# A two-layer decoder step on one core: sample attention in column tiles, value projections spread over its steps, and pooling with two buffers

## The chip, the core and the metric

The kernel runs on one core of a Trainium2 chip. The metric is device time in microseconds (us). TensorE multiplies (PE in the rows; PEld are its weight loads), VectorE is DVE, ScalarE is ACT, GpSimd is POOL, SyncE is SP. DVEq, ACTq and SPq are the engines' instruction streams, where semaphore and transfer-issuing instructions stand.

## The reference

Two layers; each takes 1024 prompt rows and 8 sample rows (one new token for each of 8 sequences), 1032 in all. What matters here of one layer:

```python
pv, pg, c_q, c_kv, k_r, ag, mg_pool, mg_attn = split_in(x @ w_in)
# sample attention, for each of 8 sequences with 1024 cached rows in 8 pages
s = (q_lat . past_lat + q_rope . past_rope, and the same with the new row) * SM_SCALE
p = softmax(s)                      # 8 heads x 1025 keys
o = (p[:PAST] @ past_lat + p[PAST:] @ lat) @ w_uv
# pooling: 4 groups of 128 channels, windows 2, 4, 8, 16 over v_ext = pv with its prefix
m = running_mean(v_ext, window) - v_ext
y = (m @ pool_w) * pool_scale * silu(pg)
# the merge
sub = (sigmoid(mg_pool) * (y @ pool_up) + sigmoid(mg_attn) * (o * silu(ag)) @ attn_up) @ w_out
```

## The kernel before

Tensors lie channel-major: 128 channels on the partitions, 1032 columns of rows. A projection unit (`unit`, L514) multiplies 128 output channels with 1024 input channels. Each fp32 operand is split into a high and a low part (`XH`, `XL`; `WH`, `WL`), so one k step is 3 products of 3 column thirds (344 columns each), and a full unit is 72 matmuls. Its result fills three PSUM banks; two such sets alternate (`unit_free[0]`, `unit_free[1]`). Weights come in pieces of 512 columns through a ring of four; SyncE loads them in the order of `SLABS`, GpSimd splits them (`split`, L441).

At the end of a layer's prompt attention comes **sample attention** (L765 to L791). Its query step (L766) forms the queries in latent space. Then for each sequence b: `sample_scores` (six matmuls of 512 columns, 8 output rows, and three tiny ones for the new key), VectorE's maximum (`sample_max`), ScalarE's exponential (L1031), `sample_turn` (nine transposes), a copy, `sample_values` (eight matmuls of 256 columns and one for the new row), a scaling by the reciprocal sum (L1343), and `sample_back` (two transposes). The scores of sequence b + 2 are issued between the turn and the values of b. An fp32 matmul is two records in the trace. Cache pages are loaded by SyncE (`sample_pages`, L377), 8 transfers of 320 KB for a sequence, into 4 buffers; the page numbers are read into registers first (L379). A last product with `UVF` (L789) gives `OT` its sample columns, and `s_done` lets pooling begin.

**Pooling** (L794 to L810) runs over four groups g. TensorE computes a value unit (`pv`), a gate unit (`pg`), then waits for `mix_ready` and computes the small mix unit (`pw`, 9 matmuls). ScalarE copies the values to `PVX` and forms the sigmoid of the gate (L1050). VectorE builds the window sums by doubling (L1370), scales and subtracts (L1373), splits the result into `MXH` and `MXL` (L1384, L1385), multiplies gate with sigmoid (L1388), multiplies the mix product in (L1391) and splits again (`PMH` L1394, `PML` L1395, `h_done`). `PVX`, `SGB`, `SPGB`, `MXF`, `MXH`, `MXL` exist once. ScalarE starts group g + 1 only after `h_done` of group g.

**The merge** (L816) begins when `og_done` (the split of the attention output, `OGL` at L1357) and all of `h_done` are there. ScalarE loads its gates and the layer's input embeddings after `h_done` too (L1058 to L1070); VectorE's first product there is L1409.

## Time and profile before

| | us |
|---|---|
| median of 3 runs | 2221.58 (2217.4 to 2222.84) |
| the profiled execution | 2222.26, its span 2220.4 |
| TensorE busy | 2036.7 (92%) |
| VectorE busy | 915.8 (41%) |
| GpSimd busy | 760.6 (34%) |
| ScalarE busy | 509.6 (23%) |
| TensorE's mean granted clock | 0.971 of full speed |

The busy time of TensorE counts the latency of its records, so it is no measure of a full array; what counts is the distance between the starts of records. A row of the chain tells when a piece of it starts, how long it is, and what it is; a row of the timeline has start, duration, engine, line, and the tiles written and read, with the number of records it merges.

### The profile page before, as it was taken

To read this page: it belongs to the slowest core of one execution; us is meant where nothing else is said; L and a number is where in the kernel's file an instruction comes from. 1 tells how busy PE (TensorE), PEld (TensorE's weight loads), DVE (VectorE), ACT (ScalarE), POOL (GpSimd) and SP (SyncE) were. 2 spreads that over 40 slices of the span, in tenths; PEclk is the share of its full clock that TensorE was granted. 3 is DMA by queue.
4 is the path that set the end of the run, shared out by engine and by line. 5 is a ranking of instruction groups with operands and counts; after the bars stand their busy time and mean duration, and the time that the engine had idled before them with its cause. 6 is when DMAs were issued, how large, how long until landed. Compare 5 with 4: busy or idle time off the path is not lost.

```text
span 2220.4 us, 33806 instructions
## 1 busy us (share of the span) xinstructions
PE 2036.7 (92%) x12406; PEld 1844.7 (83%) x12406; DVE 915.8 (41%) x1488; ACT 509.6 (23%) x899; POOL 760.6 (34%) x761
## 2 busy tenths in 40 slices
PE   2998999989998999999869989999999999999995
PEld 1997888872598999999869879888527989999994
DVE  7244566652255111421355445666423531142216
ACT  3123444441101100200132244444211110020002
POOL 5332334420044333443343334334201433334434
PEclk9999999999999999999979999999999999999997
DMA  3114112336112221111111231104450122211111
GB/s 117 58 44 157 31 49 63 102 107 235 61 43 82 76 64 52 48 45 52 43 35 44 70 117 62 52 31 135 162 190 27 46 92 73 64 46 45 53 61 77
DMA packets 90955, 167.08 MB, mean 75 GB/s; under 512 B 11640, under 2 KB 36488, under 8 KB 90414
## 3 DMA queue, kind: packets, MB, share of 16 engines
q1 hardware_dynamic: 74244, 135.43, 19.6%
q10 hardware_dynamic: 16572, 29.89, 3.6%
q8 instruction: 76, 1.25, 0.2%
q14 instruction: 63, 0.52, 0.1%
HBM read 141.74 MB, written 24.00 MB: 75 GB/s over the span
## 4 chain that ended last, share of the span: by engine, by line
PE 75%; DVE 10%; issue 7%; ACT 6%; ACTq 1%; DMA 1%; POOL 1%; DVEq 0%; SPq 0%; POOLq 0%
PE PS L525 57%; PE PS L546 4%; DVE MX L1291 3%; PE PS L616 3%; PE PS L646 3%; ACT PB L1019 2%; ACT PTH L862 2%; PE PS L603 2%; PE PS L619 1%; PE PS L671 1%; DVE PS L1290 1%; PE PS L579 1%; DVE STAT L1119 1%; ACT FST L862 1%; PE PS L568 1%
## 5 line engine op out<-in xcount | busy, mean ns | idle before, releaser
L448 POOL CAST WH<-RAW 128x512 fp32r<-128x512 f32 (+3 forms) x296 | 192.0, 649 | 1023.5 <-DMA RAW<-in_wstream 1023.5
L450 POOL TENSOR_TENSOR WL<-RAW,WH 128x512 fp32r<-128x512 f32 (+3 forms) x296 | 386.9, 1307 | 23.9
L525 PE MATMUL PS<-XH,WH 128*128 128x344 f32 x1632 | 351.6, 324 | 9.0 <-DVEq L1389 5.5
L525 PE MATMUL PS<-XL,WH 128*128 128x344 f32 x1632 | 348.7, 322 | 0.0
L525 PE MATMUL PS<-XH,WL 128*128 128x344 f32 x1632 | 348.3, 322 | 0.0
L525 PEld LDWEIGHTS PS<-XH,WH 128*128 128x128 f32 x1632 | 275.2, 189 | 12.8 <-DVEq L1389 7.2
L525 PEld LDWEIGHTS PS<-XH,WL 128*128 128x128 f32 x1632 | 276.5, 190 | 0.0
L525 PEld LDWEIGHTS PS<-XL,WH 128*128 128x128 f32 x1632 | 275.9, 189 | 0.0
L471 POOL TENSOR_SCALAR PB<-PB,RC 128x128 f32<-128x128 f32 (+7 forms) x128 | 96.1, 750 | 332.0 <-DVE RC L1273 328.6
L546 PE MATMUL PS<-XH,WH 128*128 128x344 f32 x384 | 127.6, 332 | 30.6 <-ACT FST L862 30.6
L1019 ACT ACTIVATE PB<-PS,NB 128x128 f32<-128x128 f32 (+7 forms) x128 | 95.0, 742 | 188.6 <-DVE NB L1292 187.8
L546 PE MATMUL PS<-XL,WH 128*128 128x344 f32 x384 | 124.2, 323 | 0.0
L546 PE MATMUL PS<-XH,WL 128*128 128x344 f32 x384 | 123.6, 322 | 0.0
L1413 DVE TENSOR_TENSOR SGP<-PS,SGP 128x1032 f32<-128x1032 f32 x16 | 19.7, 1233 | 246.6 <-PE PS L525 246.6
L546 PEld LDWEIGHTS PS<-XH,WH 128*128 128x128 f32 x384 | 72.6, 189 | 42.7 <-ACT FST L862 42.0
L1279 DVE TENSOR_TENSOR PTL<-PS,PTH 128x512 fp32r<-128x512 f32 (+3 forms) x128 | 75.7, 592 | 70.7 <-ACT PTH L862 69.7
L1291 DVE TENSOR_REDUCE MX<-PS 128x1 f32<-128x128 f32 (+7 forms) x128 | 97.0, 758 | 4.4
L458 POOL TENSOR_TENSOR HT<-HT,GB 128x1024 f32<-128x1024 f32 (+1 forms) x27 | 70.2, 2614 | 75.1 <-ACT HT L875 63.4
L862 ACT ACTIVATE PTH<-PS 128x512 fp32r<-128x512 f32 (+1 forms) x192 | 86.9, 488 | 34.0 <-PE PS L579 33.4
L1443 DVE TENSOR_TENSOR MR<-PS,MR 128x1032 f32 x16 | 19.7, 1233 | 154.3 <-PE PS L525 154.3
L568 PE MATMUL PS<-KH,QH 128*128 128x512 f32 (+1 forms) x192 | 75.4, 393 | 8.7 <-DVEq L1252 8.7
L525 PE MATMUL PS<-MH,WH 128*128 128x344 f32 x384 | 81.3, 320 | 0.0
(213 smaller groups left out, 3567.6 us busy)
## 6 DMA issues: line engine op xcount, KB each, us to landing
RAW<-in_wstream SPq DMA_DIRECT2D x232, 256.0 KB, 2.6
PGR<-in_pages SPq DMA_DIRECT2D x96, 320.0 KB, 4.7
PGA<-in_pages SPq DMA_DIRECT2D x32, 320.0 KB, 4.9
spill_g<-FST ACTq DMA_DIRECT2D x48, 172.0 KB, 1.9
SGL<-spill_g ACTq DMA_DIRECT2D x16, 516.0 KB, 4.4
...
```

Of the source, the lines that this page charges most:

```text
L448: pool.tensor_copy(WH[:, slot, 0:size], RAW[:, slot, 0:size]).then_inc(w_high[slot], 1)
L450: pool.tensor_tensor(WL[:, slot, 0:size], RAW[:, slot, 0:size], f(WH[:, slot, 0:size]), ALU.subtract).then_inc(w_split[slot], 1)
L458: pool.tensor_tensor(HT[0:n, t, :], HT[0:n, t, :], GB[0:n, :], ALU.mult).then_inc(ht_mul, 1)
L471: pool.tensor_scalar(PB[:, n % 2, 0:keys], PB[:, n % 2, 0:keys], RC[:, n:n + 1], 1.0, ALU.mult, ALU.mult).then_inc(nm_done, 1)
L525: last = nc.tensor.matmul(PS[:, 3 * par + c, 0:CH], w[:, slot, at], x(k)[:, c * CH:(c + 1) * CH], start=(k == 0 and n == 0), stop=(k == kt ...
L546: last = nc.tensor.matmul(PS[:, FILL_BANK, 0:CH], w[:, slot, (k % 4) * P:(k % 4 + 1) * P], x[:, k, c * CH:(c + 1) * CH], start=(step == 0) ...
L568: last = nc.tensor.matmul(score_banks(n)[:, c:c + w], q[:, h, j * P:(j + 1) * P], k[:, h, c:c + w], start=(m == 0), stop=(m == 2))
L616: nc.tensor.matmul(PS[0:N_HEADS, 3 * par + c, :], QLT[:, k, b, :], pg[:, page, KV_LORA + k * P:KV_LORA + (k + 1) * P], start=(k == 0), sto ...
L862: return nc.scalar.activation(dst, src, ACT.Copy)
L1019: nc.scalar.activation(PB[:, n % 2, 0:keys], score_banks(n)[:, 0:keys], ACT.Exp, bias=NB[:, n:n + 1], scale=SCALE, accum_out=SUM[:, n:n + ...
L1279: v.tensor_tensor(PTL[:, 0:w, c0:c0 + P], PS[:, 6, 0:w * P].rearrange("p (k c) -> p k c", c=P), f(PTH[:, 0:w, c0:c0 + P]), ALU.subtract).t ...
L1291: own(v.tensor_reduce(MX[:, n:n + 1], row[:, 0:(j + 1) * P], AX_X, ALU.max))
```

## The change

- **Sample attention.** The scores of one sequence are laid out over four groups of 32 partitions (`ROWS`), two pages each: 12 matmuls of 256 columns, each writing one group of 32 output rows (8 of them used). The exponential covers 257 columns on 128 partitions, each group with its own maximum. Two transposes turn it. Values are 8 matmuls of 256 columns, again one group of 32 rows each. The new row is added by VectorE from `LATB`, a copy on all partitions. The four groups are joined once for all sequences: maxima and sums are turned (`mg_done`), weights are formed (`dw_ready`, `ww_ready`, `wn_ready`, `selw_ready`) and 16 matmuls apply them (`olt_done`). Sequences are no longer interleaved; each is finished before the next.
- **Value projections.** The four `pv` units leave the pooling loop. Their 288 matmuls are issued by `pv_fill` one by one: 24 after the query step, then 12, 8 and 13 in each sequence, after its scores, turn and values. They use two PSUM banks in turn; ScalarE evacuates each third (`pvx_evac`).
- **Pages.** Three buffers in place of four, and two transfers for each page: 512 columns on 128 partitions and 128 columns on 32. SyncE's order of pages and weight slabs changes; the `UKT` load waits for the last prompt scores.
- **Pooling.** `SGB`, `SPGB`, `MXF`, `MXH` are doubled, `PVX` and `STT` hold all four groups. The order of units is `POOL_ORDER`. The copies `MXH` and `PMH` move from VectorE to ScalarE, the subtraction `OGL` to GpSimd. The first gate unit lies inside the joining step. In the merge, TensorE waits for `h_done` only before the pool product.

```diff
+ROWS = 32
+BUFS = 3
...
+POOL_ORDER = (("pg", 0), ("pg", 1), ("pw", 0), ("pg", 2), ("pw", 1), ("pg", 3), ("pw", 2), ("pw", 3))
...
- + [x for g in range(4) for x in (("pv", g, KD, 2, 1), ("pg", g, KD, 2, 1), ("pw", g, 1, 1, 1))]
+ + [("pv", g, KD, 2, 0) for g in range(4)]
+ + [(n, g, *(((KD, 2) if n == "pg" else (1, 1))), 1) for n, g in POOL_ORDER]
...
+PV_BANKS, PV_STEP = (2, 5), (12, 8, 13)
+PV_FIRST = 24
+def pv_part(b, part):
+    lo = PV_FIRST + sum(PV_STEP) * b + sum(PV_STEP[:part])
+    return lo, lo + PV_STEP[part]
...
+            if b >= BUFS:
+                sp.wait_ge(so, DEC * l + b - BUFS + 1)
+                sp.sem_inc(spare, 1)
             for g, page in enumerate(ids):
-                sp.dma_start(pages_of(b)[:, g, :],
-                             pages[bass.ds(l * N_PHYS + page, 1)].rearrange("a p c -> (a p) c")
+                src = pages[bass.ds(l * N_PHYS + page, 1)].rearrange("a p c -> (a p) c")
+                sp.dma_start(PAGES[b % BUFS][:, g, 0:2 * KV_LORA], src[:, 0:2 * KV_LORA]).then_inc(pg_in[b % BUFS], 16)
+                sp.dma_start(PAGES[b % BUFS][0:QK_ROPE, g, 2 * KV_LORA:], src[0:QK_ROPE, 2 * KV_LORA:]
+                             ).then_inc(pg_in[b % BUFS], 16)
...
         products(sp, l, B_F + 5 * (PAIRS - 1) + 2)
         sp.sem_inc(spare, 1)
         sample_pages(0)
...
+        sample_pages(1)
         slab(l, B_H)
         sp.wait_ge(sc_done, 16 * (PAIRS * l + PAIRS))
         sp.sem_inc(spare, 1)
-        sample_pages(1)
+        sp.dma_start(UKT[:], ukt[bass.ds(l, 1)].rearrange("a d h c -> (a d) h c")).then_inc(uk_in, 16)
+        sp.wait_ge(lat_out[0], 160 * l + 160 + 1)
+        sp.sem_inc(spare, 1)
+        sp.dma_start(LATB[:], lat_s[bass.ds(l, 1)].rearrange("a b o c -> a (b o c)").to_broadcast([P, DEC * KV_LORA])
+                     ).then_inc(aux_in, 16)
+        sample_pages(2)
         slab(l, B_H + 1)
         sp.wait_ge(ot_free, PAIRS * l + PAIRS)
         sp.sem_inc(spare, 1)
-        for b in range(2, DEC):
+        sp.dma_start(UVF[:], uvf[bass.ds(l, 1)].rearrange("a p k n -> (a p) k n")).then_inc(aux_in, 16)
+        sp.dma_start(STR[:], state[bass.ds(l, 1)].rearrange("a b r c -> (a b r) c")).then_inc(str_in, 16)
+        sample_pages(3)
+        slab(l, B_H + 2)
+        for b in range(4, 7):
             sample_pages(b)
-        sp.wait_ge(s_done, l + 1)
-        sp.dma_start(STR[:], state[bass.ds(l, 1)].rearrange("a b r c -> (a b r) c")).then_inc(str_in, 16)
-        for s in range(B_H + 2, B_M):
+        slab(l, B_H + 3)
+        sample_pages(7)
+        for s in range(B_H + 4, B_M):
...
+            m = s - slab_of("pg", 2)
+            if 0 <= m < PAIRS:
+                pool.wait_ge(og_high, PAIRS * l + m + 1)
+                pool.sem_inc(spare, 1)
+                pool.tensor_tensor(OGL[:, m, :], OT[:, m, :], f(OGH[:, m, :]), ALU.subtract).then_inc(og_done, 1)
...
+    def pv_fill(l, span):
+        for n in range(*span):
+            chunk, step = divmod(n, 24)
+            g, c = divmod(chunk, 3)
+            k, (w, x) = step // 3, ((WH, XH), (WH, XL), (WL, XH))[step % 3]
+            slot, q = piece_of(l, B_H + g, k // 4)
+            if step == 0 and chunk >= 2:
+                pe.wait_ge(pvx_free, 12 * l + chunk - 1)
+            if c == 0 and step % 12 == 0:
+                pe.wait_ge(w_split[slot], q + 1)
+            last = nc.tensor.matmul(PS[:, PV_BANKS[chunk % 2], 0:CH], w[:, slot, (k % 4) * P:(k % 4 + 1) * P],
+                                    x[:, k, c * CH:(c + 1) * CH], start=(step == 0), stop=(step == 23))
+            if c == 2 and step % 12 == 11:
+                last.then_inc(w_used[slot], 1)
+            elif step == 23:
+                last.then_inc(pv_filled, 1)
     def sample_scores(l, b):
-        par, buf, pg = b % 2, b % BUFS, pages_of(b)
-        pe.wait_ge(pg_in[buf], 128 * ((DEC // BUFS) * l + b // BUFS + 1))
+        par, pg = b % 2, PAGES[b % BUFS]
+        pe.wait_ge(pg_in[b % BUFS], 256 * (uses(l, b) + 1))
         if b >= 2:
             pe.wait_ge(sex, DEC * l + b - 1)
...
+        pe.sem_inc(spare, 1)
+        for k in range(KC + 1):
+            for c in range(4):
+                page = slice(2 * c, 2 * c + 2)
+                lhs = QLT[:, k, b, :] if k < KC else QRO[:, b, :]
+                lo = KV_LORA + k * P
+                rhs = pg[:, page, lo:lo + P] if k < KC else pg[0:QK_ROPE, page, lo:lo + P]
+                nc.tensor.matmul(PS[c * ROWS:(c + 1) * ROWS, par, 0:2 * PAGE], lhs, rhs, start=(k == 0), stop=(k == KC))
         for k in range(KC):
...
                          start=False, stop=True).then_inc(ssc, 1)
...
+        for p in range(2):
+            last = nc.tensor.transpose(PS[:, 6 + par, p * P:(p + 1) * P], PSS[:, par, p * P:(p + 1) * P], IDENT[:])
+        last.then_inc(spt, 1)
     def sample_values(l, b):
-        par = b % 2
+        par, pg = b % 2, PAGES[b % BUFS]
         pe.wait_ge(ptt, DEC * l + b + 1)
...
+        for p in range(2):
+            for c in range(4):
+                last = nc.tensor.matmul(PS[c * ROWS:(c + 1) * ROWS, 6 + par, 2 * P:2 * P + KV_LORA],
+                                        PTT[:, par, p * P + c * ROWS:p * P + (c + 1) * ROWS],
+                                        pg[:, 2 * c + p, 0:KV_LORA], start=(p == 0), stop=(p == 1))
+        last.then_inc(so, 1)
...
+        pv_fill(l, (0, PV_FIRST))
         pe.wait_ge(ql_ready, l + 1)
...
         for b in range(DEC):
+            sample_scores(l, b)
+            pv_fill(l, pv_part(b, 0))
+            if b == 0:
+                pe.wait_ge(ot_free, PAIRS * l + PAIRS)
             sample_turn(l, b)
...
+            pv_fill(l, pv_part(b, 1))
             sample_values(l, b)
...
+            if b == 2:
+                pe.wait_ge(str_in, 16 * l + 16)
+                pe.sem_inc(spare, 1)
+                for g in range(4):
+                    last = nc.tensor.transpose(PS[:, 4, g * DEC * POOL_BUF:(g + 1) * DEC * POOL_BUF],
+                                               STR[:, g * P:(g + 1) * P], IDENT[0:DEC * POOL_BUF, 0:DEC * POOL_BUF])
+                last.then_inc(st_done, 1)
+            pv_fill(l, pv_part(b, 2))
+        pe.wait_ge(o_norm, DEC * l + DEC - 1)
+        pe.sem_inc(spare, 1)
+        nc.tensor.transpose(PS[0:DEC, 6, 0:P], MXA[:], IDENT[:])
+        nc.tensor.transpose(PS[0:DEC, 6, P:2 * P], SUA[:], IDENT[:]).then_inc(mg_done, 1)
+        pe.wait_ge(pvx_free, 12 * (l + 1))
+        pe.wait_ge(st_evac, l + 1)
+        def gate_unit(g):
+            unit(l, slab_of("pg", g), rows(XH), rows(XL))
+        def mix_unit(g):
+            pe.wait_ge(mix_ready, 4 * l + g + 1)
+            unit(l, slab_of("pw", g), lambda k: MXH[:, g % 2, :], lambda k: MXL[:, g % 2, :])
+        gate_unit(0)
+        pe.wait_ge(wn_ready, l + 1)
+        pe.sem_inc(spare, 1)
+        nc.tensor.transpose(PS[:, 6, 2 * P:2 * P + DEC], WS[:], IDENT[0:DEC, 0:DEC]).then_inc(wn_done, 1)
+        pe.wait_ge(o_norm, DEC * l + DEC)
+        pe.wait_ge(selw_ready, l + 1)
+        for b in range(DEC):
+            for k in range(KC):
+                at = (k * DEC + b) * N_HEADS
+                last = nc.tensor.matmul(PS[:, 7, at:at + N_HEADS], OLS[:, b, k * P:(k + 1) * P], SELW[:, b, :],
+                                        start=True, stop=True)
+        last.then_inc(olt_done, 1)
+        for g in range(4):
+            last = nc.tensor.transpose(PS[0:23, 6, g * P:(g + 1) * P], PVX[:, g, PAD + T - 23:PAD + T], IDENT[:])
+        last.then_inc(pvt_done, 1)
+        pe.wait_ge(aux_in, 32 * l + 32)
+        pe.wait_ge(olt, l + 1)
...
         last.then_inc(os_done, 1)
-        pe.wait_ge(s_done, l + 1)
+        gate_unit(1)
         for g in range(4):
...
+            mix_unit(g)
+            if g + 2 < 4:
+                gate_unit(g + 2)
         pe.wait_ge(og_done, PAIRS * (l + 1))
-        pe.sem_inc(spare, 1)
-        pe.wait_ge(h_done, 4 * l + 4)
         pe.sem_inc(spare, 1)
         with pe.Fori(0, KD // 2) as i:
             for c in range(0, 6, 3):
                 unit(l, B_M + c, rows(OGH), rows(OGL), i, 6)
                 unit(l, B_M + c + 1, rows(XH), rows(XL), i, 6)
+                pe.wait_ge(h_done, 4 * l + 4)
...
+        def pvx_evac(q):
+            g, c = divmod(q, 3)
+            if c == 2:
+                products(act, l, B_H + g)
+            else:
+                act.wait_ge(pv_filled, 8 * l + 2 * g + c + 1)
+            copy(PVX[:, g, PAD + c * CH:PAD + (c + 1) * CH], PS[:, PV_BANKS[q % 2], 0:CH]).then_inc(pvx_free, 1)
+        act.wait_ge(ot_free, PAIRS * l + PAIRS)
+        for q in pv_ended(-1):
+            pvx_evac(q)
         for b in range(DEC):
             par = b % 2
             act.wait_ge(smx, DEC * l + b + 1)
             if b >= 2:
...
+                act.wait_ge(o_norm, DEC * l + b - 1)
+            nc.scalar.activation(PSS[:, par, :], PS[:, par, 0:2 * PAGE + 1], ACT.Exp, bias=NBS[:, b:b + 1], scale=SCALE,
+                                 accum_out=SUA[:, b:b + 1]).then_inc(sex, 1)
+            if b == 3:
+                act.wait_ge(st_done, l + 1)
+                copy(STT[:].rearrange("p g r -> p (g r)"), PS[:, 4, 0:4 * DEC * POOL_BUF]).then_inc(st_evac, 1)
+            for q in pv_ended(b):
+                pvx_evac(q)
+        act.wait_ge(dw_ready, l + 1)
+        nc.scalar.activation(WW[:], DW[:], ACT.Exp, scale=SCALE).then_inc(ww_ready, 1)
+        def pool_gate(g):
+            s = slab_of("pg", g)
             products(act, l, s)
...
+            if g >= 2:
+                was = slab_of("pg", g - 2)
+                act.wait_ge(unit_free[par_of(was)], q_of(l, was) + 2)
+            nc.scalar.activation(thirds(SGB[:, g % 2, :]), bank_set(par_of(s)), ACT.Sigmoid).then_inc(sg_ready, 1)
+        def mix_copy(g):
+            act.wait_ge(mix_done, 4 * l + g + 1)
+            if g >= 2:
+                products(act, l, slab_of("pw", g - 2))
+            copy(MXH[:, g % 2, :], MXF[:, g % 2, :]).then_inc(mix_high, 1)
+        def product_copy(g):
+            act.wait_ge(ph_ready, 4 * l + g + 1)
+            copy(PMH[:, g, :], SPGB[:, g % 2, :]).then_inc(pm_high, 1)
+        pool_gate(0)
+        act.wait_ge(pvt_done, l + 1)
+        copy(PVO[:], PS[0:23, 6, :]).then_inc(pvt_evac, 1)
...
+        act.wait_ge(s_done, l + 1)
+        for m in range(PAIRS):
+            copy(OGH[:, m, :], OT[:, m, :]).then_inc(og_high, 1)
+        mix_copy(0)
+        for g in range(4):
+            if g < 3:
+                pool_gate(g + 1)
+                mix_copy(g + 1)
+            product_copy(g)
...
+        for b in range(DEC):
             par = b % 2
             dve.wait_ge(ssc, DEC * l + b + 1)
...
+            v.memset(PS[ROWS:2 * ROWS, par, 2 * PAGE:2 * PAGE + 1], MASKED)
+            own(v.memset(PS[2 * ROWS:P, par, 2 * PAGE:2 * PAGE + 1], MASKED))
+            own(v.tensor_reduce(MXA[:, b:b + 1], PS[:, par, 0:2 * PAGE + 1], AX_X, ALU.max))
+            v.tensor_scalar(NBS[:, b:b + 1], MXA[:, b:b + 1], -SCALE, None, ALU.mult).then_inc(smx, 1)
+            dve.wait_ge(spt, DEC * l + b + 1)
+            v.tensor_copy(PTT[:, par, :], PS[:, 6 + par, 0:2 * P]).then_inc(ptt, 1)
+            dve.wait_ge(so, DEC * l + b + 1)
+            if b == 0:
+                dve.wait_ge(aux_in, 32 * l + 32)
+            v.scalar_tensor_tensor(out=OLS[:, b, :], in0=LATB[:, b, :], scalar=PSS[:, par, 2 * PAGE:2 * PAGE + 1],
+                                   in1=PS[:, 6 + par, 2 * P:2 * P + KV_LORA], op0=ALU.mult, op1=ALU.add
+                                   ).then_inc(o_norm, 1)
+        groups = [slice(c * ROWS, (c + 1) * ROWS) for c in range(4)]
+        dve.wait_ge(mg_done, l + 1)
...
+        last.then_inc(dw_ready, 1)
+        dve.wait_ge(ww_ready, l + 1)
...
+        last.then_inc(wn_ready, 1)
+        dve.wait_ge(wn_done, l + 1)
...
+            last = v.tensor_scalar(SELW[:, b, :], SEL[:], WNS[:, b:b + 1], None, ALU.mult)
+        last.then_inc(selw_ready, 1)
...
+        dve.wait_ge(s_done, l + 1)
+        for b in range(2):
+            dve.wait_ge(fill_out[b], 192 * l + 192 + 1)
+        def mixed(g, window):
+            if g >= 2:
+                products(dve, l, slab_of("pw", g - 2))
+            have, width = PVX[:, g, :], 1
+            dst = MXF[:, g % 2, :]
...
+        def gated(g):
+            par = par_of(slab_of("pg", g))
             dve.wait_ge(sg_ready, 8 * l + 4 + g + 1)
...
+            own(v.tensor_tensor(thirds(SPGB[:, g % 2, :]), bank_set(par), thirds(SGB[:, g % 2, :]), ALU.mult))
             dve.sem_inc(unit_free[par], 1)
-            own(v.tensor_copy(PMH[:, g, :], SPGB[:]))
-            v.tensor_tensor(PML[:, g, :], SPGB[:], f(PMH[:, g, :]), ALU.subtract).then_inc(h_done, 1)
+        def mix_low(g):
+            dve.wait_ge(mix_high, 4 * l + g + 1)
+            v.tensor_tensor(MXL[:, g % 2, :], MXF[:, g % 2, :], f(MXH[:, g % 2, :]), ALU.subtract).then_inc(mix_ready, 1)
+        def mixed_product(g):
+            s = slab_of("pw", g)
+            par = par_of(s)
+            products(dve, l, s)
+            v.scalar_tensor_tensor(out=thirds(SPGB[:, g % 2, :]), in0=bank_set(par),
+                                   scalar=GL[:, KQ + KC + g:KQ + KC + g + 1], in1=thirds(SPGB[:, g % 2, :]),
+                                   op0=ALU.mult, op1=ALU.mult).then_inc(ph_ready, 1)
+            dve.wait_ge(ph_ready, 4 * l + g + 1)
+            dve.sem_inc(unit_free[par], 1)
+            dve.wait_ge(pm_high, 4 * l + g + 1)
+            if g == 3:
+                dve.wait_ge(pvo_out, 32 * l + 32)
+            v.tensor_tensor(PML[:, g, :], SPGB[:, g % 2, :], f(PMH[:, g, :]), ALU.subtract).then_inc(h_done, 1)
+        mixed(0, POOL_WINDOWS[0])
+        gated(0)
+        mix_low(0)
+        for g in range(4):
+            if g < 3:
+                mixed(g + 1, POOL_WINDOWS[g + 1])
+                gated(g + 1)
+                mix_low(g + 1)
+            mixed_product(g)
         own.end()
```

## Rows read from the trace of the kernel before

**Rows 1.** Windows, layer 0: busy times of the engines, clock, DMA share, GB/s

```profile
core 0: us, PE busy (x) PEld busy (x) DVE busy (x) ACT busy (x) POOL busy (x), PEclk, DMA share, GB/s
492.34:594.36 102.02, 96.20 (x424) 31.06 (x425) 21.52 (x66) 10.06 (x18) 3.69 (x4) 0.95 0.51 176
594.36:703.25 108.89, 100.53 (x620) 98.84 (x621) 60.51 (x63) 14.61 (x21) 43.30 (x40) 0.97 0.15 44
```

**Rows 2.** The chain that ended last: start, us, what; both layers

```profile
492.34 3.68 PE PS L768 x32
...
524.89 1.81 PE PS L616 x4
...
535.96 1.81 PE PS L616 x4
...
591.84 1.97 PE PS L789 x16
...
594.36 13.15 PE PS L525 x72
...
607.62 11.41 PE PS L525 x72
...
1581.50 3.68 PE PS L768 x32
...
1792.03 388.75 PE PS L525 x2448
```

**Rows 3.** Windows of two short stretches of sample attention, layer 0

```profile
497.00:502.00 5.00, 4.72 (x6) 0.47 (x6) 0.14 (x2) 0.00 (x0) 2.65 (x4) 0.50 0.50 164
524.00:535.00 11.00, 10.77 (x47) 3.19 (x47) 2.24 (x7) 1.20 (x2) 0.00 (x0) 1.00 0.70 240
```

**Rows 4.** Timeline of one sequence, layer 0: weight loads of transposes; value matmuls

```profile
513.35 0.57 PEld L635 LDWEIGHTS PS<-IDENT,PSS 8*128 8x128 f32 x8
...
519.79 3.62 PE L646 MATMUL PS<-PGA,PTT 128*8 128x256 f32 x16
```

**Rows 5.** Groups by form, prompt attention: count, busy us, mean ns, idle before

```profile
L485 POOL TENSOR_TENSOR QL<-QRAW,QH 128x1032 fp32r<-128x1032 f32 x3 | 7.2, 2414 | 0.0
...
L1019 ACT ACTIVATE PB<-PS,NB 128x256 f32<-128x256 f32 x7 | 3.3, 475 | 10.1 <-DVE NB L1292 10.1
L1291 DVE TENSOR_REDUCE MX<-PS 128x1 f32<-128x256 f32 x7 | 3.0, 425 | 0.2
```

**Rows 6.** Groups by form, sample attention and pooling of layer 0

```profile
L646 PE MATMUL PS<-PGR,PTT 128*8 128x256 f32 x96 | 21.7, 379 | 0.5 <-DVE PTT L1334 0.5
...
L1394 DVE CAST PMH<-SPGB 128x1032 fp32r<-128x1032 f32 x4 | 5.5, 1382 | 0.6 <-DVE SPGB L1391 0.2
...
L1388 DVE TENSOR_TENSOR SPGB<-PS,SGB 128x1032 f32<-128x1032 f32 x4 | 4.9, 1232 | 10.5 <-ACT SGB L1050 10.5
L1357 DVE TENSOR_TENSOR OGL<-OT,OGH 128x1032 fp32r<-128x1032 f32 x4 | 4.7, 1231 | 1.0 <-ACT OGH L862 1.0
...
L1050 ACT ACTIVATE SGB<-PS 128x1032 f32<-128x1032 f32 x4 | 4.1, 1032 | 39.9 <-PE PS L525 39.9
...
L1384 DVE CAST MXH<-MXF 128x1032 fp32r<-128x1032 f32 x4 | 3.8, 945 | 0.1
...
L1320 DVE TENSOR_SCALAR SS<-SS 8x1 f32<-8x1 f32 x8 | 1.1, 142 | 0.3
```

**Rows 7.** Timeline of SyncE: page transfers of sequences 2, 3 and 7, layer 0

```profile
499.20 0.86 SPq L384 DMA_DIRECT2D PGR<-in_pages  x2
...
508.06 0.86 SPq L384 DMA_DIRECT2D PGR<-in_pages  x2
...
557.48 4.00 SPq L384 DMA_DIRECT2D PGR<-in_pages  x8
```

**Rows 8.** Timeline at the start of the merge, layer 0

```profile
703.25 1.22 PE L525 MATMUL PS<-OGH,WH 128*128 128x344 f32 x3 [4.51 <-DVE PML L1395]
...
715.12 1.23 DVE L1409 TENSOR_TENSOR SGA<-PS,SGA 128x1032 f32<-128x1032 f32 x1
...
722.48 0.63 PE L525 MATMUL PS<-PMH,WH 128*128 128x344 f32 x3
```

251 lines of the change are left out of this document (82 added, 169 removed).

## The prediction

> **What bounds the kernel now.** I read the page first (TensorE is busy for nine tenths of the span), then the chain that ended last, to see which waits lie on it, and the windows of the two stages that the diff touches. [rows 1] are those stages in layer 0: sample attention lasts 102.02 us and pooling 108.89 us, 210.9 together. [rows 2] give the same two for layer 1: from 1581.50 to 1792.03, 210.5 us. The chain runs through TensorE in both. In sample attention TensorE is itself the limit: one sequence follows another every 11.07 us (524.89 to 535.96 in [rows 2]) and TensorE is busy for 10.77 of 11.00 us, while the transfers take 0.70 of the DMA engines [rows 3]. So a sequence gets shorter only by fewer or overlapping TensorE records. In pooling TensorE needs eight units at 11.41 (72 records of 344 columns, 0.158 each, [rows 2]) and four small ones at about 1.5, 97 us in all; some 12 us of the 108.9 are waits for VectorE, the last of them the 4.51 us before the merge [rows 8].
>
> The sum is made against the profiled execution: 2222.3 us, its span 2220.4, the median of the runs 2221.58, which is the same within 0.3%. That is also about what a measurement of this kernel can tell from no change.
>
> **Part 1: where the value projections go.** They leave the pooling stage (4 x 11.41 = 45.6 us) and come back whole: 24 matmuls behind the query step (3.8 us) and 33 in each of eight sequences (33 x 0.158 = 5.2 us). TensorE saves nothing by that. What it gains is cover: the waits between scores, exponential, turn and values. I check that the cover is long enough. From scores to exponential lie two small memsets, a reduction of 257 columns (0.43), a scaling (0.14) and the exponential (0.48), with hand-overs and the read-out of the sum about 1.7 us [rows 5, 6]; 12 matmuls cover 1.9. A copy of 256 columns takes no longer than the reduction of [rows 5], and 8 matmuls cover 1.3. If this cover were gone, up to 0.5 us per sequence would come back. ScalarE's evacuations, three for every two sequences and shorter each than that exponential, lie in its idle time.
>
> **Part 2: column tiles.** Nothing in the trace has two column tiles, so this is the disputed price. Scores become 12 matmuls of 256 columns in 24 records; values 8 matmuls in 16 records. From above: one at a time, as the value records now run (16 in 3.62 us, so 0.216 each, [rows 4]): 5.2 and 3.5 us. From below: the shortest spacing of records in the trace, eight weight loads in 0.57 us, 0.071 each [rows 4]: 1.7 and 1.1 us. A matmul here is two records on the same tile, the second of which must follow the first; with records starting in order, only the second of one tile and the first of the next can overlap. That is half of the upper price, 0.108 a record: 2.6 and 1.7 us. I take it. A sequence then costs 5.2 (fill) + 2.6 + 1.7 + 0.3 (two transposes) + 0.4 (six records of the new key at 0.071) + 0.5 for seven changes between the full array and tiles (I take 0.07 each; from none to the 0.38 that one value record lasts, [rows 6]) = 10.7 us; 9.3 at the lower and 15.1 at the upper price.
>
> The Trainium skill, TensorEngine Tiling (Array Packing), Key Properties, says that different tiles can load weights and multiply in parallel, and that a change of tiling mode drains the array; no row here shows either. The Trainium skill, TensorE: Matmul & The Clock Gate, in its part on packing small matmuls, adds that matmuls start and end in program order, which is where the half overlap would come from. By the first page alone four tiles would run at once, and the sum would be that of the second rival below.
>
> **Part 3: what SyncE must issue.** Each page is now two transfers, 16 per sequence. SP loads eight page numbers and issues eight transfers in 8.86 us (499.20 to 508.06, [rows 7]), 0.52 us for each issue (eight in 4.00). Eight more make it 13.0 us a sequence, longer than TensorE's 10.7. Nothing less than that is bought by prefetch: sets 0 to 2 are there early, set 3 waits for the values of sequence 0, at 509.8. From there: 8.4 to issue set 3, 0.9 for a weight slab, 3 x 13.0 for sets 4 to 6, 0.9 for the last value slab, 13.0 for set 7, some 3 us to land: 575. TensorE would begin sequence 7 at 501.8 + 7 x 10.7 = 576.7. So SP is level with TensorE and costs nothing at this price; the fourth value slab (issued at 559, split at 563) meets a fill due at 564. Bytes are no bound: fewer of them per sequence, in much the same time as the 240 GB/s at a share of 0.70 [rows 3].
>
> **Part 4: the stage, added up for layer 0.**
> The query step starts at 492.34 and lasts 3.68 [rows 2]. The 24 fills end at 496.0 + 3.8 + 2.0. The 2.0 is clock: behind the same small matmuls the granted clock is 0.50 from 497 to 502, which is the 1.2 GHz level [rows 3]; dense fills should leave it sooner, so I take half of a stretch like that one. That is 501.8. Eight sequences at 10.7 end at 587.4. 0.7 for the last evacuation before the banks are free. The first gate unit 11.4, under which the first half of the joining step lies (about 2.2 us of small VectorE and ScalarE work, priced at nothing). Then the rest of the join, with TensorE uncovered: weights turned and eight small scalings 1.5, 32 joining records as in the query step 3.7, copy and hand-over 0.7, the last product 1.97 (16 such records in [rows 2]): 7.8. Now 607.3, plus 0.3 for the gating.
>
> From here the other three gate units and four mix units need 34.2 + 6 = 40 us of TensorE, plus 1.7 for a cold start (13.15 against 11.41, [rows 2]). VectorE is longer: its 60.51 us of the stage [rows 1] lose the three groups that move to ScalarE and GpSimd, 4.7 + 3.8 + 5.5 [rows 6], which leaves 46.5. About 4.2 of that comes after the merge may begin. The order of waits adds some 4.5: each gate product (1.23) waits for ScalarE's sigmoid (1.03), each low part for ScalarE's copy. So the merge begins 47 us later, at 654.6. GpSimd's four subtractions at 2.41 [rows 5] lie beside the gate units and cost nothing; pushed late they would delay the splits of the merge.
>
> In the merge the gate loads wait until pooling has fully ended, now about 6 us after TensorE started the merge. Today the first merge product is ready 12 us after the start (715.12 + 1.23) and wanted at 722.48 [rows 8], 6 us of slack. That slack goes and some 2 us are lost. Total 656.6 against 703.25: 46.7 us saved in a layer. Twice that, with layer 1 the same: 2222.3 - 93.4 = **2129 us**.
>
> **Rivals.**
> - Tiles one at a time. For: every record in the trace waits for its predecessor's columns. A sequence costs 15.1, the stage 35 us more: a saving of 11.5 a layer, 2199 us. Against: the array's columns are independent work. Chance 0.27.
> - All four tiles at once (what the first page says), 9.3 us a sequence. SP then sets the pace: set 7 is in at 574, the end at 583, 4.5 less a layer: 2120; if the second issue of a page costs half of the first's 0.52 us, 2106. Chance 0.17.
> - Slower: tiles one at a time, and each of the 56 changes of mode in a layer drains the array for a whole record (0.38, 0.31 more than I count): 17 us a layer beside a saving of 11.5, 2233 us. It decides from 0.2 us more a change; with overlap it would take 0.8. Against: between scores of 128 and of 32 rows, a change too, TensorE shows no more idle time than elsewhere. Chance 0.04.
> - The double buffering hides nothing, because VectorE's chain is the bound of the stretch in any order, and tiles run singly: 10 to 12 us a layer go, and the time is within 0.3%, 2220. Chance 0.04.
> - My forecast, half overlap with SP level: 0.48; its own range 2110 to 2150.
>
> **The numbers.** The overlapping cases (0.65) lie between 2105 and 2150, single tiles at 2199; both are needed for 8 in 10, so the range is 2105 to 2203. Faster takes the forecast, the full overlap and nearly all of the single tiles: 0.90. Within 0.3%: 0.05. Slower: 0.05.
>
> **What would show it.** The spacing of 256-column score records: 0.108, 0.216 or below. The period of a sequence, and what ends TensorE's idle time before scores: the pages (SP) or nothing. Sixteen page issues some 8.4 us long without gaps between sets. The stretch from the last product of the join to the merge: 47 us, VectorE nearly full. A wait before the first pool product of the merge. It goes wrong if the records of tiles cost more than the full ones, if the waits in a sequence outlast their fills, or if a value slab, queued behind pages, comes late.

## The result, and the profile after

The changed kernel takes 2146.01 us in the median (2142.11 to 2150.11 in four runs) where the kernel before takes 2220.32: a ratio of 0.9666 with an interval of 0.9644 to 0.9688. It is faster by 74.3 us. The forecast was 2129 us, 93.4 less than before, and the measured time is 17 us above it. The profiled execution is the longest of the four, 2150.11 us with a span of 2148.3.

The page first: TensorE's share of busy time hardly moved, so it says nothing on where the 74 us came from.

```profile
PE 1945.2 (91%) x12492; PEld 1846.6 (86%) x12492; DVE 890.9 (41%) x1502; ACT 518.0 (24%) x921; POOL 770.8 (36%) x769
```

The chain that ended last says where. Layer 0 from the query step on, and the two ends of the same stretch of layer 1 (start, us, what):

```profile
496.86 4.46 PE PS L813 x32
501.32 6.29 PE PS L656 x24
507.61 1.56 PE PS L676 x24
...
578.72 4.58 DMA PAGES<-in_pages
583.43 1.64 PE PS L676 x24
...
592.85 11.62 PE PS L563 x72
...
606.17 4.63 PE PS L860 x32
...
611.69 3.27 PE PS L870 x16
614.96 13.35 PE PS L563 x72
...
650.20 12.94 PE PS L563 x72
...
1547.82 4.15 PE PS L813 x32
...
1739.48 369.28 PE PS L563 x2340
```

From the query step to the first gate unit is 592.85 - 496.86 = 96.0 us. A page transfer stands in the middle of it: the last sequence waited for data. From 514.39 to 578.72, before that transfer, the chain holds nothing but SyncE's issues and its loads of page numbers. The join with TensorE uncovered lasts from the end of the gate unit (604.47) to 614.96, 10.5 us. Then TensorE alone: its waits in the rest of the stage and at the merge's first pool product.

```profile
570.52 0.62 PE L656 MATMUL PS<-XH,WH 128*128 128x344 f32 x1 [9.66 <-POOL WL L485]
...
583.43 1.07 PE L676 MATMUL PS<-PAGES,QLT 128*32 128x256 f32 x16 [1.17 <-DMA PAGES<-in_pages]
...
630.75 0.74 PE L563 MATMUL PS<-XH,WH 128*128 128x344 f32 x3 [1.03 <-DVEq L1501]
...
650.20 1.22 PE L563 MATMUL PS<-XH,WH 128*128 128x344 f32 x3 [6.41 <-DVEq L1501]
...
666.89 1.23 PE L563 MATMUL PS<-MXH,WH 128*128 128x344 f32 x3 [2.35 <-DVE MXL L1506]
669.64 0.89 PE L563 MATMUL PS<-OGH,WH 128*128 128x344 f32 x3
...
689.07 0.73 PE L563 MATMUL PS<-PMH,WH 128*128 128x344 f32 x3 [1.99 <-DVEq L1546]
```

From the query step to the first pool product of the merge the kernel before needs 722.48 - 492.34 = 230.1 us [rows 2, 8]. The kernel after needs 689.07 - 496.86 = 192.2, and 1739.48 - 1547.82 = 191.7 in layer 1. That is 37.9 us a layer and 75.8 for both, a little more than the whole gain. Between the spans of the two profiled executions the gain is 72.1 us (2220.4 and 2148.3), since the query step of layer 0 begins 4.5 us later than before (496.86 for 492.34). The profiles of the kernels with the change have it between 493 and 498 us, and no run shows why. The forecast of 46.7 saved wanted 183.4. So 8.8 us a layer are missing, 17.6 in all, which is about the distance from 2129 to 2146. The experiments look for them in two places: the sequences, which end when forecast but wait for SyncE, and the 51.9 us from 614.96 to the last mix unit at 666.89.

SyncE's own timeline has the first page transfer of sets 3 to 7 and the fourth value slab (`L365`):

```profile
514.39 0.34 SPq L414 DMA_DIRECT2D PAGES<-in_pages  x1
...
528.42 0.33 SPq L414 DMA_DIRECT2D PAGES<-in_pages  x1
...
542.30 0.34 SPq L414 DMA_DIRECT2D PAGES<-in_pages  x1
...
555.58 0.34 SPq L414 DMA_DIRECT2D PAGES<-in_pages  x1
...
564.88 0.85 SPq L365 DMA_DIRECT2D RAW<-in_wstream  x2
...
570.49 0.33 SPq L414 DMA_DIRECT2D PAGES<-in_pages  x1
```

Sets follow each other every 13.3 to 14.9 us. TensorE's records of one sequence are 5.2 of fills, 1.6 of scores and 1.0 of values. The slab is issued at 564.88, landed and split by 570.5, and a fill has waited 9.66 us for it.

### The profile page after: what moved, and what is told of

Its sections match the earlier page's. It is cut to its first block, busy times and chain, and to the rows that moved or that the text cites. A ratio compares the mean times of both kernels' runs of the same rounds, so it can differ in the third digit from the quotient of the medians.

```text
span 2148.3 us, 34366 instructions
## 1 busy us (share of the span) xinstructions
PE 1945.2 (91%) x12492; PEld 1846.6 (86%) x12492; DVE 890.9 (41%) x1502; ACT 518.0 (24%) x921; POOL 770.8 (36%) x769
## 4 chain that ended last, share of the span: by engine, by line
PE 66%; DVE 10%; issue 9%; ACT 7%; SPq 4%; DMA 2%; ACTq 2%; POOL 1%; DVEq 0%; POOLq 0%
PE PS L563 52%; PE PS L584 4%; DVE MX L1393 3%; ACT PB L1087 2%; ACT PTH L930 2%; PE PS L641 2%; PE PS L656 2%; SPq L415 1%; SPq L414 1%; PE PS L716 1%; SPq L407 1%; DVE PS L1392 1%; PE PS L617 1%; DMA PLR<-in_ple 1%; DVE STAT L1219 1%
## 5 line engine op out<-in xcount | busy, mean ns | idle before, releaser
L485 POOL TENSOR_TENSOR WL<-RAW,WH 128x512 fp32r<-128x512 f32 (+3 forms) x296 | 377.9, 1277 | 23.8
L563 PE MATMUL PS<-XH,WH 128*128 128x344 f32 x1440 | 312.4, 325 | 18.4 <-DVEq L1501 14.9
L563 PE MATMUL PS<-XL,WH 128*128 128x344 f32 x1440 | 308.6, 323 | 0.0
L563 PE MATMUL PS<-XH,WL 128*128 128x344 f32 x1440 | 308.3, 323 | 0.0
L563 PEld LDWEIGHTS PS<-XH,WH 128*128 128x128 f32 x1440 | 245.6, 191 | 21.8 <-issue 17.6
L563 PEld LDWEIGHTS PS<-XL,WH 128*128 128x128 f32 x1440 | 244.7, 191 | 0.0
L563 PEld LDWEIGHTS PS<-XH,WL 128*128 128x128 f32 x1440 | 244.4, 190 | 0.0
L506 POOL TENSOR_SCALAR PB<-PB,RC 128x128 f32<-128x128 f32 (+7 forms) x128 | 95.8, 748 | 331.5 <-DVE RC L1375 331.5
L584 PE MATMUL PS<-XH,WH 128*128 128x344 f32 x384 | 128.3, 334 | 30.3 <-ACT FST L930 30.3
L584 PE MATMUL PS<-XL,WH 128*128 128x344 f32 x384 | 124.8, 325 | 0.0
L584 PE MATMUL PS<-XH,WL 128*128 128x344 f32 x384 | 124.3, 324 | 0.0
L584 PEld LDWEIGHTS PS<-XH,WH 128*128 128x128 f32 x384 | 73.1, 190 | 42.5 <-ACT FST L930 41.8
L656 PE MATMUL PS<-XH,WH 128*128 128x344 f32 x192 | 68.7, 358 | 18.4 <-POOL WL L485 18.4
L716 PE MATMUL PS<-IDENT,HT 128*128 128x128 f32 (+1 forms) x144 | 30.9, 398 | 57.8 <-issue 22.1
```

Source lines behind the costliest of these rows:

```text
L485: pool.tensor_tensor(WL[:, slot, 0:size], RAW[:, slot, 0:size], f(WH[:, slot, 0:size]), ALU.subtract).then_inc(w_split[slot], 1)
L506: pool.tensor_scalar(PB[:, n % 2, 0:keys], PB[:, n % 2, 0:keys], RC[:, n:n + 1], 1.0, ALU.mult, ALU.mult).then_inc(nm_done, 1)
L563: last = nc.tensor.matmul(PS[:, 3 * par + c, 0:CH], w[:, slot, at], x(k)[:, c * CH:(c + 1) * CH], start=(k == 0 and n == 0), stop=(k == kt ...
L584: last = nc.tensor.matmul(PS[:, FILL_BANK, 0:CH], w[:, slot, (k % 4) * P:(k % 4 + 1) * P], x[:, k, c * CH:(c + 1) * CH], start=(step == 0) ...
L656: last = nc.tensor.matmul(PS[:, PV_BANKS[chunk % 2], 0:CH], w[:, slot, (k % 4) * P:(k % 4 + 1) * P], x[:, k, c * CH:(c + 1) * CH], start=( ...
L716: last = nc.tensor.transpose(PS[:, 6 - 2 * (t % 2) + k // 4, (k % 4) * P:(k % 4) * P + n], HT[0:n, t, k * P:(k + 1) * P], IDENT[0:n, 0:n])
```

## The experiments

Layer 0 is read throughout. Ratios are to the kernel before, measured beside each; the kernel after has 0.9666. One stretch of one profile can differ by 3 us with the same code: from the query step to the first gate unit, which experiments 6, 7 and 8 leave as it is, they took 92.8, 93.5 and 96.1 us. So a difference of that size in a single stretch isn't read as an effect unless the times bear it out.

**1. One transfer a page.** A page's rows go in one transfer of 640 columns again: more bytes, half the issues.

```diff
-    sp.dma_start(PAGES[b % BUFS][:, g, 0:2 * KV_LORA], src[:, 0:2 * KV_LORA]).then_inc(pg_in[b % BUFS], 16)
-    sp.dma_start(PAGES[b % BUFS][0:QK_ROPE, g, 2 * KV_LORA:], src[0:QK_ROPE, 2 * KV_LORA:]
-                 ).then_inc(pg_in[b % BUFS], 16)
+    sp.dma_start(PAGES[b % BUFS][:, g, :], src).then_inc(pg_in[b % BUFS], 16)
...
-    pe.wait_ge(pg_in[b % BUFS], 256 * (uses(l, b) + 1))
+    pe.wait_ge(pg_in[b % BUFS], 128 * (uses(l, b) + 1))
```

> The changed kernel with one transfer for each page, 640 columns on 128 partitions, as before the change: 8 issues per sequence in place of 16, and 2.6 MB in place of 2.2. Theory A (SyncE's issuing paces sequences 3 to 7): loads of page numbers and issues take 8.9 us a sequence, less than TensorE's 8.75 to 9.3, so sequences run at TensorE's pace, the page waits and the 9.7 us wait for the fourth value slab go, and the stretch from the query step to the first gate unit falls from 96.0 to about 82 us in each layer: some 2118 us, ratio to the kernel before 0.954. Theory B (the bytes or the landing of the pages pace them): more bytes, so not faster than 2146, and the waits for pages stay.

Measured: 2119.77 us, ratio 0.9548 (0.9522 to 0.9573), 26 us under the kernel after. Its chain:

```profile
494.15 4.05 PE PS L811 x32
...
557.64 1.56 PE PS L674 x24
...
566.37 1.56 PE PS L674 x24
...
575.72 11.62 PE PS L561 x72
```

Sequences follow each other every 8.7 us (557.64 to 566.37) with TensorE as the limit, and the first gate unit starts 81.6 us after the query step, against 96.0. Layer 1 gives the same 14.4; twice that is the 26 us and a little more. The transfers take 0.73 of the DMA engines between 498 and 560, more than in the kernel after (0.56 over its sequences), and cost nothing. The number of issues bounds the changed kernel there; bytes don't.

**2. The value slab ahead.** The fourth value slab is issued before set 6, not behind it.

```diff
-                for b in range(4, 7):
-                    sample_pages(b)
-                slab(l, B_H + 3)
-                sample_pages(7)
+                sample_pages(4)
+                sample_pages(5)
+                slab(l, B_H + 3)
+                sample_pages(6)
+                sample_pages(7)
```

> The changed kernel with the fourth value slab put ahead of the pages of sequences 6 and 7 in SyncE's order. Theory A (SyncE's queue is full as a whole): the 9.7 us wait before the fill goes, but the pages of sequence 7 land at the same time as now, so the end of sequence 7 moves by less than 1 us: 2146, ratio 0.966. Theory C (the slab's place in the queue is the cost, the pages are in time): 9 us less in each layer, 2128, ratio 0.958.

Measured: 2142.82 us, ratio 0.9647 (0.9619 to 0.9675). The interval overlaps that of the kernel after. The wait of 9.66 us is gone, but the pages of the last sequence are now late:

```profile
496.50 4.53 PE PS L814 x32
...
578.68 2.18 DMA PAGES<-in_pages
580.99 2.94 PE PS L677 x24
...
593.41 11.65 PE PS L564 x72
```

The gate unit starts 96.9 us after the query step, as before the edit. The 9.66 us beside the slab were a symptom: SyncE's queue is full, and what is moved ahead in it makes the next thing late.

**3. Tile by tile.** The two loops of the scores, and those of the values, are exchanged: each column tile gets all its records before the next one starts.

```diff
-                for k in range(KC + 1):
-                    for c in range(4):
+                for c in range(4):
+                    for k in range(KC + 1):
...
-                for p in range(2):
-                    for c in range(4):
+                for c in range(4):
+                    for p in range(2):
```

> The changed kernel with the loops of score and value matmuls exchanged: all of one column tile, then the next. If neighbouring records overlap only where they are on different tiles and start in order, scores take 24 x 0.213 less three overlaps, 4.5 us in place of 1.6, and values 2.8 in place of 1.0; a sequence costs TensorE 13.4 us, and the stretch from query step to first gate unit grows by some 20 us in each layer (part of it is hidden in the waits for SyncE): about 2186, ratio 0.985. If each tile has its own queue, so that order does not matter: 1.6 and 1.0 as now, 2146. If only half overlap came from the pairing of two records of one matmul, nothing in between would be seen in the present order, where the trace already shows 0.065 us a record.

Measured: 2192.70 us, ratio 0.9869 (0.9838 to 0.9901), 47 us slower than the kernel after. The time is near what was expected, but the reason is not the one expected. TensorE's timeline, half of one sequence's scores and its values:

```profile
516.53 1.05 PE L676 MATMUL PS<-PAGES,QLT 128*32 128x256 f32 x4
517.51 0.61 PE L676 MATMUL PS<-PAGES,QRO 32*32 32x256 f32 x2
518.05 1.05 PE L676 MATMUL PS<-PAGES,QLT 128*32 128x256 f32 x4
...
526.58 1.09 PE L700 MATMUL PS<-PAGES,PTT 128*32 128x256 f32 x16
```

The scores went from 1.6 to 6.1 us (four tiles at 1.53 each), but the sixteen value records still take 1.09, although neighbours now share a tile. Order alone can't be the cause. What the scores have and the values have not is a change from 128 rows to 32 and back in every tile.

**4. The same order, one change of rows.** As experiment 3, with the four products of 32 rows behind all those of 128; a single run.

```diff
-                for c in range(4):
-                    for k in range(KC + 1):
+                for c, k in [(c, k) for c in range(4) for k in range(KC)] + [(c, KC) for c in range(4)]:
```

> The third experiment again, but with the four matmuls of 32 rows (the rope part) after all eight of 128 rows, which stay tile by tile. Theory A (each tile takes its own records, whatever the order; a change between 128 and 32 rows keeps the next tile from starting): scores go back from 6.1 to about 1.6 us a sequence, though neighbouring records are on the same tile, and the time is that of the changed kernel, about 2146. Theory B (neighbouring records must be on different tiles to overlap): scores stay at 4.5 us or more, 2180 or more.

Measured: 2146.74 us, as the kernel after, and the scores are back at their price:

```profile
516.52 1.09 PE L676 MATMUL PS<-PAGES,QLT 128*32 128x256 f32 x16
517.54 0.63 PE L676 MATMUL PS<-PAGES,QRO 32*32 32x256 f32 x8
```

Sixteen records of 128 rows take 1.09 us here and 1.07 in the kernel after, eight of 32 rows 0.63. The tiles overlap whatever the order. A change between 128 and 32 rows lets nothing past it: with eight such groups instead of two, each tile's records ran alone.

A short window inside the first row shows how they overlap (columns as in [rows 1]; x counts the records in flight):

```profile
516.60:516.74 0.14, 0.14 (x4) 0.09 (x8) 0.00 (x0) 0.00 (x0) 0.00 (x0) 1.00 0.40 146
```

Four records are in flight 0.08 us after the first one started. The program's first four are all of one tile, and records of one tile start 0.22 us apart (in experiment 3 four take 0.98 from start to start and two 0.54; the same window holds one there). So these four are the first records of the four tiles, and the records of this kernel don't start in program order.

**5. The fills first.** On experiment 1: all 288 value matmuls ahead of the sequences, their slabs ahead of the pages. This takes the cover away and leaves the tiles.

```diff
-PV_BANKS, PV_STEP = (2, 5), (12, 8, 13)
-PV_FIRST = 24
+PV_BANKS, PV_STEP = (2, 5), (0, 0, 0)
+PV_FIRST = 288
...
-                sample_pages(3)
                 slab(l, B_H + 2)
-                for b in range(4, 7):
-                    sample_pages(b)
                 slab(l, B_H + 3)
-                sample_pages(7)
+                for b in range(3, DEC):
+                    sample_pages(b)
```

> The kernel of the first experiment (one transfer for each page) with all 288 value matmuls ahead of sequence 0, none in the sequences. It prices the cover. Bare, a sequence takes 1.6 + 0.2 scores, 1.7 to the exponential, 0.3 turn, 0.7 copy, 1.0 values: 5.5 us, and sequences 3 to 7 then wait for SyncE at 8.9 us each. Query step 4.5, fills 48, three sequences at 5.5, five at 8.9: 111 us from the query step to the first gate unit against some 82, so 29 us more in each layer than the first experiment: about 2175. If the chain between the engines is longer than I think, more; if the fills cover nothing that matters, the same as the first experiment.

Measured: 2183.80 us, ratio 0.9828 (0.9798 to 0.9859), 64 us slower than experiment 1. Two sequences on TensorE's timeline, and a window over the last five (busy times of the engines, clock, DMA share, GB/s):

```profile
558.06 0.41 PE L687 MATMUL PS<-IDENT,PSS 128*128 128x128 f32 x2 [1.64 <-ACT PSS L1106]
558.99 1.94 PE L696 MATMUL PS<-PAGES,PTT 128*32 128x256 f32 x16 [0.52 <-DVE PTT L1423]
...
565.93 1.94 PE L696 MATMUL PS<-PAGES,PTT 128*32 128x256 f32 x16 [0.52 <-DVE PTT L1423]
```

```profile
566.00:609.00 43.00, 30.14 (x260) 11.86 (x260) 8.01 (x30) 3.29 (x11) 6.91 (x8) 0.58 0.74 258
```

A bare sequence takes 6.94 us, and with 5.2 us of fills in it 8.7, so the cover is worth up to 8 x 3.4 = 27 us a layer. It is worth that for two reasons. The waits for the exponential (1.64) and for the turned weights (0.52) are bare now. And with so many waits the granted clock falls towards its 1.2 GHz level: 0.58 in the window, and the value records, 1.0 to 1.1 us elsewhere, take 1.94. The last five sequences even take 7.5 to 9.3 us each, with two waits of 1 us for pages; the rest of the 32 us a layer is there. The 27 us hold both reasons; no run separates them.

**6. GpSimd's low parts on VectorE.** The four `OGL` subtractions leave GpSimd and run on VectorE behind the second group's sums.

```diff
                     if g < 3:
                         mixed(g + 1, POOL_WINDOWS[g + 1])
+                        if g == 0:
+                            for m in range(PAIRS):
+                                dve.wait_ge(og_high, PAIRS * l + m + 1)
+                                v.tensor_tensor(OGL[:, m, :], OT[:, m, :], f(OGH[:, m, :]), ALU.subtract).then_inc(og_done, 1)
                         gated(g + 1)
```

> The changed kernel with the four subtractions OGL back on VectorE, put after the second group's window sums. Theory A (they are free on GpSimd, VectorE is the bound of the stretch): VectorE gets 4.9 us more, of which it idles 3.1 at that place, so 1.8 us a layer longer: 2150, ratio 0.968. Theory B (VectorE's instructions stand still while GpSimd runs these subtractions: an instruction on 16 columns took 2.33 us and one on 8 columns 2.28): the third group's sums fall from 13.1 to about 8 us, the wait of 6.4 us before the fourth gate unit falls to 1 to 3 us, 3 to 4 us a layer net, and the cold unit after it warms up: 2138, ratio 0.963.

First the kernel after, VectorE and GpSimd beside each other between 635 and 649 (the sums end at 648.87):

```profile
635.74 1.64 DVE L1481 TENSOR_TENSOR SUMA<-PVX 128x1039 f32<-128x1039 f32 x1
...
642.45 3.32 POOL L532 TENSOR_TENSOR OGL<-OT,OGH 128x1032 fp32r<-128x1032 f32 x1
...
643.47 2.33 DVE L1486 TENSOR_TENSOR MXF<-SUMA,INV 128x16 f32<-128x16 f32 x1
...
646.50 2.35 POOL L532 TENSOR_TENSOR OGL<-OT,OGH 128x1032 fp32r<-128x1032 f32 x1
...
646.59 2.28 DVE L1493 SCALAR_TENSOR_TENSOR MXF<-RED,PVX 128x8 f32<-128x8 f32 x1
```

And VectorE in the experiment:

```profile
620.97 6.18 DVE L1527 TENSOR_TENSOR OGL<-OT,OGH 128x1032 fp32r<-128x1032 f32 x4
...
633.54 1.24 DVE L1476 TENSOR_TENSOR SUMA<-PVX 128x1039 f32<-128x1039 f32 x1
...
638.48 0.17 DVE L1481 TENSOR_TENSOR MXF<-SUMA,INV 128x16 f32<-128x16 f32 x1
```

In the kernel after an operation on 16 columns takes 2.33 us and ends at 645.80, within 0.03 us of GpSimd's subtraction (642.45 + 3.32); one on 8 columns takes 2.28 and ends with the next. Alone each takes 0.17. The third group's sums take 13.1 us beside GpSimd and 6.1 without. The Trainium skill, SBUF — State Buffer, in its section on the two sides of the memory, says that a VectorE operation with two inputs in SBUF and a GpSimd one that reads SBUF exclude each other for the whole instruction; these rows agree.

The time is 2144.14 us, though, ratio 0.9663 (0.9644 to 0.9682): no gain that can be told. The wait before the fourth gate unit fell from 6.41 to 1.19 us, but the subtractions stand in VectorE's own queue for 6.18 and make the waits before the third gate unit (2.94 for 1.03) and the last mix unit (3.35 for 2.35) longer. The stall is real, but the engine that it stalls pays nearly as much for doing the work itself.

**7. The same subtractions early on GpSimd.** All four run between the two halves of the third gate slab's split.

```diff
-                    split(l, s)
-                    m = s - slab_of("pg", 2)
-                    if 0 <= m < PAIRS:
+                    if s == slab_of("pg", 2):
+                        split(l, s, only=0)
+                        for m in range(PAIRS):
...
```

> The changed kernel with the four subtractions left on GpSimd, but all between the two pieces of the third gate slab, where VectorE has slack before the second gate product. Theory A (free wherever they stand): 2146, ratio 0.966. Theory B (they hold up VectorE): they now hold up groups one and two, which have 3.1 us of slack, and no longer group three: the wait before the fourth gate unit falls by 3 to 5 us, but the second gate product may come 1 to 3 us later: 2136 to 2144, ratio 0.963.

Measured: 2146.36 us, ratio 0.9671 (0.9649 to 0.9693). The wait before the fourth gate unit is 1.19 us here as well, that before the third is 3.93, and a new one of 1.97 stands before the first mix unit. The subtractions now run beside the first group's sums, which take 12.2 us for 3.3. The stall has moved from the third group to the first.

**8. Copies back.** This loads VectorE in the same stretch: `MXH` and `PMH` are made on VectorE again, as before the change.

```diff
-                    copy(MXH[:, g % 2, :], MXF[:, g % 2, :]).then_inc(mix_high, 1)
...
-                    copy(PMH[:, g, :], SPGB[:, g % 2, :]).then_inc(pm_high, 1)
...
+                    v.tensor_copy(MXH[:, g % 2, :], MXF[:, g % 2, :]).then_inc(mix_high, 1)
...
+                    v.tensor_copy(PMH[:, g, :], SPGB[:, g % 2, :]).then_inc(pm_high, 1)
```

> The changed kernel with the copies MXH and PMH back on VectorE (ScalarE only waits). It prices the part of the change that moved them. VectorE gets 0.95 and 1.38 us more in each of four groups, 9.3 us a layer, and loses four waits of 1.1 us for ScalarE's PMH copy. If VectorE is the bound of the stretch, 5 us a layer: 2156, ratio 0.971. If TensorE's gates are, nothing: 2146.

Measured: 2157.45 us, ratio 0.9713 (0.9698 to 0.9728), 11 us slower than the kernel after. The wait before the fourth gate unit grows to 7.42 us and that before the last mix unit to 3.37. More work on VectorE lengthens the stretch, so VectorE bounds it.

**9 and 10. The pieces together.** Experiment 9 takes 1, 2 and 6, puts the first group's sums under the first gate unit, and issues the `PLR` load as soon as ScalarE has copied the last mix. Experiment 10 also lets ScalarE copy the first mix before `OGH`, and splits the `OGL` subtractions over two groups. Against experiment 9:

```diff
+                mix_copy(0)
                 for m in range(PAIRS):
                     copy(OGH[:, m, :], OT[:, m, :]).then_inc(og_high, 1)
-                mix_copy(0)
...
-                        if g == 0:
-                            for m in range(PAIRS):
+                        if g < 2:
+                            for m in (2 * g, 2 * g + 1):
```

> A version meant to beat both: one transfer for each page, the fourth value slab earlier, OGL on VectorE after the second group's sums, the first group's sums already under the first gate unit (4 us off VectorE after the join), and the input embeddings loaded as soon as the last window sums are done, not after pooling. If the costs named so far are the true ones they add: 13 us a layer for the pages, 6 for GpSimd's subtractions (now wholly in slack), 2 for the wait at the start of the merge: 2146 - 2 x 21 = 2104, ratio 0.947. If the stretch is bound by TensorE's cold clock and the gates instead, only the pages count: 2118.

> The combined version with two changes of order: ScalarE copies the first group's means ahead of the four OGH copies (VectorE stood waiting behind them after the join), and OGL is split, two subtractions after the second group's sums and two after the third's, where VectorE idled 3.1 us. If these two places are the waits that keep the pooling stretch long, the wait before the third gate unit falls from 3.6 us to about 1, the unit after it starts less cold, 2.5 to 4 us a layer: 2103, ratio 0.948. If TensorE's waits are set by the gates' round trip alone (unit, sigmoid, product, next unit), nothing changes: 2109.

Measured: 2109.41 us (0.9510, 0.9493 to 0.9528) and 2105.15 us (0.9474, 0.9461 to 0.9487). Both beat both kernels. Experiment 9 is 10 us under experiment 1; the wait at the merge's pool product is gone. But its stretch from the join to the last mix unit is 51.8 us as in the kernel after: TensorE waits 3.61 before the third gate unit. ScalarE's four `OGH` copies (3.92 us) stand ahead of the `MXH` copy that VectorE needs, and VectorE's four subtractions (5.84 us) stand ahead of the gate product. Experiment 10 changes both, so what each brings isn't separated. The wait is then 1.03:

```profile
601.88 12.95 PE PS L557 x72
...
617.25 0.74 PE L557 MATMUL PS<-XH,WH 128*128 128x344 f32 x3 [1.03 <-DVEq L1502]
...
651.18 0.74 PE L557 MATMUL PS<-MXH,WH 128*128 128x344 f32 x3 [2.35 <-DVE MXL L1507]
```

The first row is the chain's, the others TensorE's timeline. 651.18 - 601.88 = 49.3 us, 2.5 shorter. Experiment 1, with the code of the kernel after in this stretch, had 49.9 in layer 0 too, so the stretch of one profile proves little. That the second change of order helps is shown by the two intervals, which don't overlap.

## Why the prediction was right and where it was off

The direction and the range held, and so did the cover that the value projections give. The mechanism of the forecast case did not: the tiles overlap fully and not by half, and SyncE, not TensorE, sets the pace of the sequences. That the sequences ended when forecast is luck. Step by step:

- **Column tiles (part 2), 0.108 us a record: too dear.** 24 score records take 1.56 to 1.64 us, 0.065 each, and 16 value records 1.0. That is the second rival, all four tiles at once (given 0.17), and not the half overlap (0.48). The premise that failed is "with records starting in order". That the second record of a tile follows the first is right (0.22 us apart), but the other tiles' records don't queue behind it: experiments 3 and 4 show full overlap with neighbours on one tile. The lower bound, 0.071 from weight loads, was the better row. The Trainium skill, TensorEngine Tiling (Array Packing), Key Properties, says that tiles run in parallel and that a change of mode drains the array; both experiments agree. The half overlap leaned on TensorE: Matmul & The Clock Gate, the Trainium skill's part on packing small matmuls, by which matmuls start and end in program order. The window of experiment 4, with four records in flight where that order allows one, does not agree, and the measurement decides.
- **The seven changes (part 2), 0.07 us each: somewhat too cheap.** Four tiles side by side take 0.216 us for four records, so 24 and 16 records alone are 1.30 and 0.86. With 5.2 of fills and 0.6 of transposes and new key, the 8.75 us of a sequence leave 0.8 for seven changes, an estimate of some 0.1 each. The slower rival's 0.38 is far off. Its argument against itself was a misreading: the trace of the kernel before has the price. Scores of 128 and 32 rows alternate there. Four records take 1.81 us from start to start and two take 0.95, so one takes 0.43 and each change adds 0.09:

```profile
524.82 1.88 PE L616 MATMUL PS<-PGR,QLT 128*8 128x512 f32 x4
526.63 1.02 PE L619 MATMUL PS<-PGR,QRO 32*8 32x512 f32 x2
527.58 1.88 PE L616 MATMUL PS<-PGR,QLT 128*8 128x512 f32 x4
```

- **SyncE (part 3), level with TensorE: the step that hid the miss.** 16 issues and eight number loads took 13.3 to 13.9 us rather than 13.0, with a slab 14.0 to 14.9, and the last set landed at 583.30, 86.4 us after the query step, where 82.7 were forecast. The first issue of set 3, 17.5 us after the query step, was right. With the sequence at 8.75 us and not 10.7, TensorE waited for SyncE (9.66 + 1.17 us). Two errors of opposite sign, TensorE too slow and SyncE too fast, gave 96.0 us where 95.8 were forecast. The rival's own sum, 4.5 us less a layer, did not come either, because sets are slower than it assumed. Experiment 1 shows what the tiles alone bring: 81.6 us.
- **Cover (part 1): right.** With the transfers out of the way TensorE is busy for all of the 80.85 us from 494.15 to 575.00 (windows of experiment 1); experiment 5 puts its worth at up to 27 us a layer.
- **The join (part 4), 7.8 us: took 10.5.** The 32 joining records took 4.63 for 3.7, the last product 3.27 for 1.97. The granted clock was 0.70 between 604.5 and 615. The term was mis-sized by taking durations from a busier place; 2.7 us a layer. The same 32 records took from 3.87 us (experiment 6, granted clock 0.95) to 6.71 us (experiment 3, 0.52, near the 1.2 GHz level), so this term varies with the clock.
- **The stretch to the merge, 47 us: took 54.7** (614.96 to 669.64). The step that failed is that GpSimd's subtractions "cost nothing". They stall VectorE by 7 us in the third group (experiment 6) and TensorE then waits 6.41. But freeing VectorE of them gained nothing measurable, as it must do that work then; so 47 us looks out of reach for this set of instructions in this order (no run reached it), and how the 7.7 us divide between the stall, hand-overs (the waits of 1.03 and 2.35) and cold units (13.35 and 12.94 for 11.6) isn't settled. Moving the copies to ScalarE was right and is worth 11 us (experiment 8). What the second buffers and the new order of units bring was not tested apart.
- **The merge: the wait right, its price not.** A wait of 2 us at the first pool product was forecast, 1.99 was measured. But from the merge's start to that product it is 19.4 us (669.64 to 689.07) and was 19.2 before (703.25 to 722.48), so 0.2 are lost and not 2.

The sum, measured less forecast: 0.2 in the sequences, 0.2 in the gate unit, 2.7 in the join and 7.4 behind it (the 0.3 of gating counted in), less 1.8 between the merge's start and its first pool product, 19.4 us where 21.2 were forecast. That gives the 8.8 us a layer but for rounding. The second term is a gate unit of 11.6 us for 11.4.
